# Moving the V-cache stores, the lambda work and some weight splits in a fused encoder step

## The edit

The seven stores of the new V caches and window caches, with the waits ahead of them, stand behind the load of query/key tile 3 instead of that of tile 6 in SyncE's queue. ScalarE's `Exp` for lambda stands behind all copies of V instead of ahead of the second half of them. VectorE splits all of the two last V blocks and tiles 2 and 3 before its lambda sums, memsets and coefficients, which stood between these splits before. The number of fill steps changes in some rounds, and so does the place of some splits.

```diff
@@ -61,9 +61,9 @@
 
 LEAD = 2
 FILL_START = (4, 2)
-FILL = ((0, 3), (1, 2), (1, 0), (1, 1), (3, 1), (1, 0), (1, 0), (1, 1), (0, 0), (1, 4), (1, 0), (1, 0), (1, 2), (0, 1), (0, 3), (2, 2), (2, 0), (3, 0), (1, 2), (2, 0), (0, 3), (0, 5), (1, 2), (0, 5), (2, 1), (0, 5), (0, 3), (2, 3), (0, 2), (1, 4), (0, 1), (2, 1), (0, 3), (1, 0), (3, 1), (0, 3), (1, 0), (4, 0), (2, 1), (1, 11))
-ACT_SPLITS = (0, 0, 1, 0, 0, 0, 2, 0, 0, 3, 2, 0, 0, 3, 0, 5)
-DVE_SPLITS = (0, 7, 3, 4, 2, 2, 6, 3, 3, 4, 5, 0, 5, 5, 3, 2)
+FILL = ((0, 2), (2, 1), (1, 1), (1, 1), (3, 1), (1, 0), (1, 0), (1, 1), (0, 0), (2, 3), (1, 0), (1, 0), (1, 2), (0, 1), (0, 3), (1, 3), (2, 0), (3, 0), (0, 3), (2, 1), (0, 2), (0, 5), (1, 2), (0, 5), (2, 1), (0, 5), (0, 3), (2, 3), (0, 2), (1, 4), (0, 1), (2, 1), (0, 3), (1, 0), (3, 1), (0, 3), (1, 0), (4, 0), (2, 1), (1, 11))
+ACT_SPLITS = (0, 0, 1, 0, 0, 2, 2, 0, 2, 3, 2, 0, 0, 3, 0, 3)
+DVE_SPLITS = (2, 7, 3, 4, 0, 2, 6, 2, 3, 4, 5, 0, 6, 5, 1, 2)
 
 V_BLOCKS = 4
 
@@ -593,7 +593,7 @@
                 if b == 1:
                     sp.dma_start(k_all_b[:, :, 0:PAST], a["k_past_b"]).then_inc(cache_in, 16)
                     sp.dma_start(v_past_b[:], a["v_past_b"]).then_inc(cache_in, 16)
-                if b == 6:
+                if b == 3:
 
                     sp.wait_ge(rope_done, 1)
                     sp.wait_ge(v_out, 2 * TOK_TILES)
@@ -1260,9 +1260,6 @@
                     key = ("v", 2 * c + kc)
                     if kc == 0:
                         hi_block(two_on(key))
-                        if c == 1:
-                            act.wait_ge(lam_sums, 2)
-                            nc.scalar.activation(lam[:, 2:4], lam[:, 0:2], ACT.Exp).then_inc(lam_exp, 1)
                     if kc == 1:
                         for tt in range(TOK_TILES):
                             n_tok = P if tt < SEQ_TILES else DEC
@@ -1278,6 +1275,8 @@
                                                  scale=r_col[0:n_tok, 1, tt:tt + 1]).then_inc(v_out, 1)
 
 
+            act.wait_ge(lam_sums, 2)
+            nc.scalar.activation(lam[:, 2:4], lam[:, 0:2], ACT.Exp).then_inc(lam_exp, 1)
 
             def exps(n):
                 kind, t, i = UNITS[n]
@@ -1693,7 +1692,7 @@
             take_projection(0)
             lo_block(("v", 1))
             take_projection(1)
-            for c in range(2):
+            for c in range(V_BLOCKS):
                 lo_block(two_on(("v", c)))
 
             dve.wait_ge(consts_in, 32)
@@ -1706,7 +1705,8 @@
             dve.wait_ge(lam_sums, 2)
             nc.vector.memset(sq_o[:], 1.0)
             then(nc.vector.memset(o_b[:], 0.0))
-            lo_block(two_on(("v", 2)))
+
+
             dve.wait_ge(lam_exp, 1)
             then(nc.vector.tensor_tensor(lam[:, 4:5], lam[:, 3:4], lam[:, 2:3], ALU.subtract))
             then(nc.vector.tensor_scalar(lam[:, 4:5], lam[:, 4:5], -LAM_INIT, None, ALU.add))
@@ -1714,7 +1714,6 @@
             nc.vector.tensor_copy(lam[HEAD:P, 5:6], lam[HEAD:P, 4:5])
             then(nc.vector.tensor_scalar(lam[:, 6:7], gsub, 1.0 - LAM_INIT, None, ALU.mult))
             nc.vector.tensor_copy(lam[:, 7:8], lam[:, 6:7]).then_inc(coef_ready, 1)
-            lo_block(two_on(("v", 3)))
 
             def maxima(n):
 
```

## The program it belongs to

```python
h = x + 0.5 * swiglu(rmsnorm(x, g_ffn1), w1g, w1u, w1d)       # d_ff 2816
u = rmsnorm(h, g_mix)
qa, ka, va, qb, kb, vb = split(u @ w_in)                      # q, k get rotary
oa = sliding-window attention, 8 q heads, 2 kv heads, learned sinks
lam = exp(sum(lq1 * lk1)) - exp(sum(lq2 * lk2)) + lam_init
ob = differential attention: (softmax(s1) - lam * softmax(s2)) @ v, 4 heads
ob = rmsnorm(ob, g_subln) * (1 - lam_init)
h = h + concat(oa, ob) @ w_out
h = h + 0.5 * swiglu(rmsnorm(h, g_ffn2), w2g, w2u, w2d)
y = rmsnorm(h, g_final)                                       # and new K/V caches are returned
```

## The kernel as it stood

| what | value |
|---|---|
| time, median of 3 | 1112.16 us (1109.67 to 1112.32) |
| profiled execution: time / span | 1112.16 / 1110.0 us |
| PE (TensorE matmul) busy | 1075.3 us, 97% |
| DVE (VectorE) busy | 696.4 us, 63% |
| ACT (ScalarE) busy | 478.3 us, 43% |
| POOL (GpSimd) busy | 88.3 us, 8% |
| mean granted TensorE clock | 0.986 |

### One profiled run, no edit

The page is one execution under the profiler, slowest core; times in us unless marked ns, Lnnn a source line. Parts: engine busy times, 40 slices in busy tenths (PEclk is TensorE's granted clock), DMA queues, the critical chain, the costliest instruction groups (busy, mean ns, idle before and its releaser), DMA issues. The chain is left out here.

```text
span 1110.0 us, 19029 instructions
## 1 busy us (share of the span) xinstructions
PE 1075.3 (97%) x7890; PEld 1042.9 (94%) x7890; DVE 696.4 (63%) x1079; ACT 478.3 (43%) x811; POOL 88.3 (8%) x84
## 2 busy tenths in 40 slices
PE   9999999999999999899899898999999999999996
PEld 9999999999999999877788778999999999999996
DVE  6898732488874333566678766499872268886323
ACT  6536531255653232433335544354552135655222
POOL 0000000000000213022222102200000000000112
PEclk9999999999999999989999999999999999999998
DMA  5233223223222224400111212132222323222202
GB/s 204 75 114 115 66 92 94 95 93 114 77 79 86 83 98 143 128 20 3 47 52 64 72 39 71 63 105 106 102 68 91 102 77 115 76 103 79 79 27 86
DMA packets 22660, 94.43 MB, mean 85 GB/s; under 512 B 2928, under 2 KB 6000, under 8 KB 18096
## 3 DMA queue, kind: packets, MB, share of 16 engines
q1 hardware_dynamic: 22576, 93.23, 24.8%
HBM read 88.24 MB, written 4.98 MB: 84 GB/s over the span
## 5 line engine op out<-in xcount | busy, mean ns | idle before, releaser
L1419 DVE TENSOR_TENSOR w_lo<-raw,w_hi 128x1024 fp32r<-128x1024 f32 (+3 forms) x145 | 177.0, 1221 | 206.9 <-ACT w_hi L1062 206.5
L726 PE MATMUL acc<-c_hi,w_lo 128*128 128x288 f32 x952 | 282.0, 296 | 0.0
L726 PE MATMUL acc<-c_hi,w_hi 128*128 128x288 f32 x952 | 280.9, 295 | 0.0
L726 PE MATMUL acc<-c_lo,w_hi 128*128 128x288 f32 x952 | 277.6, 292 | 0.0
L646 PE MATMUL acc<-h_hi,w_hi 128*128 128x288 f32 x1024 | 222.7, 297 | 1.0 <-DVE w_lo L1419 1.0
L646 PE MATMUL acc<-h_hi,w_lo 128*128 128x288 f32 x1024 | 221.8, 296 | 0.0
L646 PE MATMUL acc<-h_lo,w_hi 128*128 128x288 f32 x1024 | 221.5, 296 | 0.0
L1062 ACT ACTIVATE w_hi<-raw 128x1024 fp32r<-128x1024 f32 (+3 forms) x145 | 149.0, 1028 | 166.2 <-PE acc L646 148.0
L726 PEld LDWEIGHTS acc<-c_lo,w_hi 128*128 128x128 f32 x952 | 180.8, 190 | 0.0
L726 PEld LDWEIGHTS acc<-c_hi,w_hi 128*128 128x128 f32 x952 | 179.0, 188 | 0.0
L726 PEld LDWEIGHTS acc<-c_hi,w_lo 128*128 128x128 f32 x952 | 178.5, 188 | 0.0
(11 more groups left out here) (205 smaller groups left out, 1307.8 us busy)
## 6 DMA issues: line engine op xcount, KB each, us to landing
raw<-in_w1gu SPq DMA_DIRECT2D x17, 1024.0 KB, 4.8
raw<-in_w2gu SPq DMA_DIRECT2D x17, 1024.0 KB, 4.8
raw<-in_w1d SPq DMA_DIRECT2D x16, 704.0 KB, 4.0
raw<-in_w2d SPq DMA_DIRECT2D x16, 704.0 KB, 4.1
raw<-in_w_qk SPq DMA_DIRECT2D x13, 512.0 KB, 3.6
raw<-in_w1gu SPq DMA_DIRECT2D x10, 512.0 KB, 4.1
raw<-in_w2gu SPq DMA_DIRECT2D x10, 512.0 KB, 3.7
raw<-in_w_out SPq DMA_DIRECT2D x8, 512.0 KB, 4.0
```

Source lines behind the costliest of these rows:

```text
L726: m = nc.tensor.matmul(acc[:, banks[side(f)], 0:HALF], w_part[:, col:col + P], x_part[:, k, c, :], start=n in (P1, P5, P2) and k == 0 and ...
L1419: return nc.vector.tensor_tensor(cols, src, hi.bitcast(FP32), ALU.subtract).then_inc(split_ready, 1)
```

## On the chip

The kernel now needs 0.77% more time.

| | before | after |
|---|---|---|
| time, median | 1112.16 us (1109.67 to 1112.32, 5 runs) | 1120.27 us (1117.89 to 1121.75, 5 runs) |
| ratio, 95% interval | | 1.0077 [1.0059, 1.0094] |
| span of the profiled execution | 1110.0 us | 1118.8 us |

The account below looks back on a forecast made before the run. The prediction took TensorE, busy for 97% of the span, to bound the kernel. It summed 1112.2 + 4.5 (stall) - 1 (fill counts) = 1115.7 us, range 1111 to 1120.5.

Parts of the forecast that it names:

- The stall and the path to it: Ahead of attention's first transposes: stores waiting for the last V copy delay tile 4's load and rounding; stall 4.5 us longer.
- The landing time of the load: Tile 4's load in the load queue: issued at about 464.9, behind a 1 MB store, landing at 469 to 470 us.
- From landing to transposes: Start of attention: ScalarE's rounding of tile 4 ends near 470.5, ahead of the exponentials; first probabilities 4.5 us later.
- The lambda work covered by the late load: VectorE after block 3's split: lambda sums, memsets and coefficients, some 3.6 us, run beside the late load, covered by it.
- A gain of 1 us from the new fill counts: TensorE's later short stalls: about 1 us less, total work unchanged, two rounds losing a step and two gaining one.

## Looking back

### Why the prediction was right in direction and too small

The main cause of the measured 8.6 us is a load that came late to an engine which works in order. Moving the cache stores ahead of query/key tile 4's load made that load wait for the last V copy and for 3.9 us of store issues. It landed 11.3 us after the last V copy, ScalarE, which rounds the tile's weights, stood idle for 9.78 us ahead of that rounding, and the first exponentials of attention stood behind it. TensorE's stall ahead of the first transposes grew from 2.23 to 8.56 us. With the stores put back alone the stall was 4.79 us and the excess over the kernel before fell from 8.6 to 3.4 us, which is what the lambda work and the tables cost together. With the stores left early and only the splits of tile 4 moved behind the first transposes, the stall was 3.65 us and the excess 2.3 us.

The prediction summed 4.5 us for the stall and minus 1 us for the new fill counts, 3.5 us in all. Against the measured 8.6 us, 1.8 us are missing in the stall, 1.6 in the rest of attention (a loss of 0.6 in place of a gain of 1), and 1.7 stay open. Point by point:

- **The stall and the path to it: right.** The prediction named the first transposes, the stores' wait for the last V copy, and the rounding of tile 4 ahead of the exponentials. The trace shows all three. The issue of the seven stores took 3.9 us, as predicted from the trace before. The last V copy ended at 459.41 and tile 4's load was issued at 463.39.
- **The landing time of the load: too early, and this is the step that failed.** The prediction put the landing 8 to 9 us after the last V copy, 4 to 5 us after the issue. It took 7.3 us. Two things are in the difference. The stores ahead count for more than was put: a load that stood alone behind the same seven stores took 5.6 us in the kernel before, a row which the prediction did not use. And three loads came out in close order, since the slots for tiles 5 and 6 were free by then too. With tile 5's load held until tile 4 had landed, the load took 6.0 us and the stall fell to 7.22 us; that is 1.3 us of the miss. Over all kernels such a load took 5.4 to 6.0 us with none right behind it and 6.8 to 7.4 us with more. The Trainium skill, "DMA: Bandwidth & Descriptors", section "Queues, rings and completion order", says that descriptors of one ring are consumed in order but that completion is not first in, first out, as a later one may finish writing before an earlier one. By it, loads behind in the same queue may run beside the one ahead, and the 1.3 us agree with that.
- **From landing to transposes: nearly right.** The exponentials began 7.5 us later than before (counted from the last V copy), but the stall grew by 6.3 us. Before, ScalarE had finished the first exponentials at 467.68 and VectorE normalised at 468.84, after the second maxima. That slack of 1.2 us was used up first. The prediction had 4.5 us for this term; 6.3 was measured. From its own times (exponentials at 465.66 before, now behind a rounding that ends near 470.5) the delay is 4.8 us, of which it put 4.5. So the delay of the exponentials was short by 2.7 us, and the slack, which it did not count, hid a part of that.
- **The lambda work covered by the late load: right, as far as the trace shows.** Alone it cost 2.55 us of stall and 3.3 us of time. In the trace of the full change the second maxima were ready at 468.9, before the load had landed, so it added nothing there. No run took the lambda work out of the full change. It would matter again once the stores are put back: that kernel's stall of 4.79 us is the lambda work with tile 4's split behind the maxima.
- **A gain of 1 us from the new fill counts: not there.** No row stood behind this term. The tables alone measured 1.0011 [0.9993, 1.0029] with 1.15 us of extra stall in it, and from the first transposes to the last scores the changed kernel lost 0.6 us more, a longer stretch of slow clock behind the stall included. Steps moved from one round to another traded short waits. From the first transposes to the second feed-forward part TensorE's other waits sum to 20.7 us before, 22.0 with the tables alone and 21.9 with the whole change: the waits on VectorE's rotary work of the projection fell from 4.9 to 4.1 us, those on copied probabilities rose from 4.6 to 6.6 with the tables alone.
- **The clock: not in the prediction.** Between the last scores and the second feed-forward part the changed kernel's trace lost another 4.4 us, of which about 1 us came back later; the granted clock over 640 to 700 us was 1.00 before and 0.91 after. The kernel with the splits of tile 4 later has the same order of work on TensorE and showed 0.97 there. The unchanged kernel's own executions differ by more than this: in 25 of them, taken beside the runs with one part changed, it took 1109.59 to 1119.06 us, at mean granted clocks from 0.991 down to 0.980, and the slowest had the lowest clock. So this part is not shown to be a cost of the change. The stall of 6.3 us with the 0.6 us behind it is 6.9 us, inside the measured 6.6 to 10.5; whether the 1.7 us from there to 8.6 (1.2 to the 8.1 of the medians) are the clock or scatter stays open.

The extra stall puts all seven kernels in the order of their extra time by the ratio. The intervals of the ratios reach about 2 us to either side (3.5 with the stores alone), so close rows are not told apart:

| what was changed in the kernel before | extra stall, us | extra time by the ratio, us | by the medians, us |
|---|---|---|---|
| tables alone | 1.15 | 1.2 | 0.9 |
| all, with tile 4's splits later | 1.42 | 2.3 | 2.7 |
| lambda work alone | 2.55 | 3.3 | 4.9 |
| all but the stores | 2.56 | 3.4 | 3.3 |
| all, with tile 5's load held | 4.99 | 5.3 | 6.2 |
| all | 6.33 | 8.6 | 8.1 |
| stores alone | 10.71 | 10.8 | 11.5 |

### What to carry to other kernels

Before putting stores ahead of a load in a queue, look for the instruction that consumes the load and for what stands in order behind it on that engine: here the rounding of a tile that nobody needed yet held up the exponentials that everybody waited for. If the store has to be early, move the consumer later as well; with both splits of that tile later it took 4.9 us off the stall here. Size a load that has been held back by the traffic ahead of it and by the loads that will be released with it, not by its median in the old trace: look there for a load in the same surroundings (5.6 us here, against a median of 3.6). And a few microseconds of work in an engine's idle time are free only where they stand; behind the last split the same 3.6 us of lambda work cost 3.3 us.

### What the runs showed of the hardware that was not expected

- A 512 KB load with a median of 3.6 us to landing took 7.3 us behind 1.4 MB of stores and with two more loads right behind it (7.4 and 6.8 us in two other kernels). With none right behind it, it took 6.0 us behind the same stores, and 5.6 and 5.4 us in two kernels without the stores' move.
- The granted clock fell to 0.50 in the long stall and stayed there after work had begun again: in the changed kernel the matmul pairs of the projection from 478.92 to 481.3 us still came 0.48 us apart, against 0.27 at full clock, which is 1.2 GHz in place of 2.4. Windows after:

```profile
472.00:475.00 3.00, 0.00 (x0) 0.00 (x0) 2.24 (x7) 3.00 (x15) 0.00 (x0) 0.50 0.30 70
475.00:478.00 3.00, 2.10 (x9) 1.65 (x9) 2.93 (x8) 2.04 (x6) 1.78 (x2) 0.50 0.31 123
478.00:481.00 3.00, 3.00 (x13) 2.73 (x12) 2.09 (x4) 0.00 (x0) 1.52 (x3) 0.50 0.02 5
```

  The kernel before had such a stretch too after its 2.23 us stall, but a shorter one, with 0.52 in the first of these windows and 0.91 in the second:

```profile
472.00:475.00 3.00, 3.00 (x15) 2.67 (x13) 2.93 (x6) 0.46 (x1) 2.58 (x4) 0.52 0.03 5
475.00:478.00 3.00, 3.00 (x22) 2.84 (x21) 0.93 (x6) 0.49 (x1) 0.00 (x0) 0.91 0.00 0
```

  In the changed kernel the next transposes came 6.0 us after the first ones in place of 5.9, with one fill step fewer between them, which is 0.8 us of work at full clock.
- The same kernel varies with the granted clock: 25 executions of the kernel before took 1109.59 to 1119.06 us, and their mean granted clocks ran from 0.991 to 0.980.
